# Later weight split, later panel step and two other PSUM banks in the HGRN2 stage of a hybrid encoder layer

## The edit

Three places are edited. The `hg v` tiles of the third and fourth block of tokens use banks 6 and 7, which the `early` units use too, in place of 0 and 1. On ScalarE one `split_hi` moves from before the exponential that gives `Hk` to behind it. On VectorE the call of `early` for level i+1, with its panel's low part where one is due, moves from between `rel` and `gather` of level i+1 to behind the product of level i; a panel is due in it for levels 1 and 5.

```diff
     for tb in range(TB):
-        b.add("hg v", tb, bank=(4, 5, 0, 1)[tb])
+        b.add("hg v", tb, bank=4 + tb)
     early(1)
@@ ScalarE
             do(q_lev[:, :, :], q_lev[:, :, :], ACT.Ln, bias=1.0).then_inc(s_hg_ln, 1)
             act.wait_ge(s_hg_ln, up(s_hg_ln))
-            split_hi()
             act.wait_ge(s_hg_ls_less_z, 1)
             do(Hk[:, :, :], U[:, :, :], ACT.Exp).then_inc(s_hg_key, 1)
             act.wait_ge(s_hg_key, up(s_hg_key))
+            split_hi()
@@ VectorE
             for i in range(LEVELS):
                 s = 1 << i
                 rel(i)
-                early(("hg sc", i) if i else ("hg z", 1))
+                if i == 0:
+                    early(("hg z", 1))
                 gather(i, 2 * (i - 1) + 1 if i else 2 * RW_LEVELS)
                 z, q = halves(Z, s), halves(Hq, s)
                 dve.wait_ge(s_hg_e_rel, 2 * i + 1)
                 dve.wait_ge(s_hq_in, 16)
                 tt(halves(q_lev, s)[:, :, s:], q[:, :, s:], z[:, :, s:], ALU.mult).then_inc(s_hg_lev, 1)
                 dve.wait_ge(s_hg_lev, up(s_hg_lev))
-            early(("hg sc", LEVELS))
+                early(("hg sc", i + 1))
```

## What the kernel has to compute

```python
u = h @ w_in                      # (512, 1024) @ (1024, 8448)
log_f = logaddexp(log(lb), log1p(-lb) + log_sigmoid(z))     # z = u's f columns; with one layer lb = 0
key = (1.0 - lb) * sigmoid(-z)
def chunk_step(state, (qc, kc, vc, lfc)):                   # vc = u's i columns
    b = cumsum(lfc)
    rel = where(causal, b[q] - b[k], -inf)
    scores = einsum('qd,kd,qkd->qk', qc, kc, exp(rel))
    o = scores @ vc + (qc * exp(b)) @ state
    state = exp(b_last) * state + (kc * exp(b_last - b)).T @ vc
o_b = rms_norm(o, norm_w) * silu(g)
```

## Where the time went without the edit

| | |
|---|---|
| median (range) of three runs, us | 1183.14 (1181.46 to 1186.47) |
| profiled execution, its own time / its span, us | 1183.14 / 1181.3 |
| busy share PE, PEld, DVE, ACT | 93%, 76%, 53%, 40% |
| 446 to 475 us (29 us): PE, DVE, ACT busy, us | 29.00, 22.46, 23.15 |
| 475 to 515 us (40 us): PE, DVE, ACT busy, us; granted clock | 35.37, 37.64, 25.34; 0.96 |
| 515 to 576 us (61 us): PE, DVE, ACT busy, us | 61.00, 37.12, 36.81 |

### Its profile

One profiled execution on the slowest core, in us unless ns is written; L12 is line 12 of the kernel. 1 busy time (PEld: TensorE's weight loads), 2 busy tenths in 40 slices (PEclk: granted clock), 3 DMA queues, 4 the chain that ended last, 5 costly groups with the idle time before them and its releaser, 6 DMA issues.

```text
span 1181.3 us, 18345 instructions
## 1 busy us (share of the span) xinstructions
PE 1102.9 (93%) x7721; PEld 892.6 (76%) x7721; DVE 622.5 (53%) x858; ACT 469.3 (40%) x576; POOL 28.0 (2%) x49
## 2 busy tenths in 40 slices
PE   4999999899999999999998999998999999999995
PEld 2788657778887678778776777886888888878874
DVE  4487666354553347956845559653354333243244
ACT  6332542223232357666556664363212212223222
POOL 0100000000000000001000010000000000000000
PEclk9999989999999999999999999998999999999998
DMA  9867513311011632139411186502253332232301
GB/s 344 269 211 243 161 63 112 108 55 47 12 48 55 240 99 81 55 102 325 159 65 54 55 291 225 164 33 92 87 174 127 127 108 81 98 107 72 107 1 71
DMA packets 106202, 145.44 MB, mean 123 GB/s; under 512 B 3188, under 2 KB 86376, under 8 KB 106120
## 3 DMA queue, kind: packets, MB, share of 16 engines
q1 hardware_dynamic: 92392, 107.15, 27.6%
q0 software_dynamic: 6240, 23.48, 5.8%
q10 hardware_dynamic: 7488, 13.63, 3.1%
HBM read 128.53 MB, written 15.73 MB: 122 GB/s over the span
## 4 chain that ended last, share of the span: by engine, by line
PE 72%; DVE 14%; ACT 8%; issue 3%; DMA 2%; ACTq 0%; SPq 0%; POOL 0%; DVEq 0%
PE bank L2018 71%; DVE wlo L1340 2%; DVE Z L1340 1%; ACT whi L859 1%; DVE q_lev L1340 1%; DMA qk<-early_out 1%; DMA cond<-in_ada_w 1%; DVE near L1778 1%; ACT gate_row L874 1%; ACT LX L1027 1%; DVE x L1340 1%; DVE SC L1340 0%; DVE mg L1340 0%; DVE f_tmp L1340 0%; DVE y L1343 0%
## 5 line engine op out<-in xcount | busy, mean ns | idle before, releaser
L2018 PE MATMUL bank<-hhi,whi 128*128 128x512 f32 (+1 forms) x832 | 335.3, 403 | 10.6 <-DVE hlo L1340 7.4
L2018 PE MATMUL bank<-hlo,whi 128*128 128x512 f32 (+1 forms) x832 | 325.4, 391 | 0.0
L2018 PE MATMUL bank<-hhi,wlo 128*128 128x512 f32 (+1 forms) x832 | 324.9, 390 | 0.0
L1340 DVE TENSOR_TENSOR wlo<-raw,whi 128x2048 fp32r<-128x2048 f32 (+1 forms) x80 | 170.6, 2133 | 253.8 <-ACT whi L859 252.8
L859 ACT ACTIVATE whi<-raw 128x2048 fp32r<-128x2048 f32 (+1 forms) x80 | 143.0, 1788 | 225.6 <-PE bank L2018 194.1
L2018 PEld LDWEIGHTS bank<-hhi,whi 128*128 128x128 f32 x832 | 159.8, 192 | 53.0 <-DVE hlo L1340 8.4
L2018 PEld LDWEIGHTS bank<-hhi,wlo 128*128 128x128 f32 x832 | 159.4, 192 | 33.2
L2018 PEld LDWEIGHTS bank<-hlo,whi 128*128 128x128 f32 x832 | 159.9, 192 | 30.4 <-issue 0.5
L2018 PE MATMUL bank<-whi,d_hi 128*128 128x512 f32 x160 | 63.3, 395 | 3.3 <-DVE d_lo L1340 3.3
L2018 PE MATMUL bank<-wlo,d_hi 128*128 128x512 f32 x160 | 63.1, 395 | 0.0
L2018 PE MATMUL bank<-whi,d_lo 128*128 128x512 f32 x160 | 63.1, 395 | 0.0
(11 more groups left out here) (343 smaller groups left out, 1553.1 us busy)
## 6 DMA issues: line engine op xcount, KB each, us to landing
raw<-in_w_in SPq DMA_DIRECT2D x33, 1024.0 KB, 5.5
raw<-in_f_in SPq DMA_DIRECT2D x22, 1024.0 KB, 5.1
raw<-in_ada_w SPq DMA_DIRECT2D x16, 1024.0 KB, 5.3
early_out<-gate_row ACTq DMA_DIRECT2D x52, 256.0 KB, 2.1
raw<-in_f_out SPq DMA_DIRECT2D x11, 1024.0 KB, 4.9
cond<-in_ada_w SPq DMA_DIRECT2D x8, 1024.0 KB, 10.8
sg<-early_out POOLq DMA_DIRECT2D x4, 1536.0 KB, 11.1
raw<-in_w_out SPq DMA_DIRECT2D x4, 1024.0 KB, 5.1
```

What stands on the lines that cost most here:

```text
L1340: return v.tensor_tensor(out_, a, b, op)
L2018: return t.matmul(out_, lhsT, rhs, start=start, stop=stop, skip_group_check=True)
```

## Expected

VectorE was taken to set the pace to its last level, with TensorE busy behind it. Waits of 5.3 + 1.4 + 1.4, about 8 us, gave 1191 us, 8 times in 10 between 1187 and 1195.

## Measured

Slower: a run takes 1.1% more time than it did.

The changed kernel takes 1194.84 us, the median of 5 runs (1193.88 to 1200.45), against 1183.14 us. The ratio is 1.011, with a 95% interval of 1.0079 to 1.0142: slower by 13 us by the ratio, of an interval of 9 to 17 us. Timed again beside an experiment, the ratio was 1.0077 (1.0059 to 1.0096), or 9 us.

What follows compares the result with a forecast made beforehand.

Steps and rivals of the forecast that it cites:

- VectorE sets the pace there: HGRN2 levels, 475 to 515 us: VectorE busy 37.64 of 40 us, so delaying its last level delays the end about as much.
- The late split at 5.3 us: ScalarE's split behind `Hk`: high part ready about 463.8, VectorE asks at 458.55, waits about 5.3 us; everything to last level shifts.
- The moved panel steps at 1.4 us each, 2.8 us in sum: VectorE behind the products of levels 0 and 4: each asks too early for its high part and waits 1.4 us.
- a lower clock: TensorE: more idle time could lower its clock, adding one or two us; not in the sum.
- The banks at nothing: `early` unit behind `hg v`: bank 6's eviction ends near 465.7, before the delayed panel at about 466.1; nothing added.
- The other side: ScalarE runs ahead between levels, removing both panel-step waits, and TensorE's slack takes part of the 5.3 us: about 1186 us.

## Review

### Why the prediction was right in direction and too small

**The main cause.** One weight panel's high part comes late. Moving ScalarE's split behind the exponential of `Hk` made VectorE wait 5.36 us for it and TensorE 3.92 us for the low part made from it. With this move alone the kernel took 7.2 us more (4.5 to 9.9), and the HGRN2 stage of its trace was 5.37 us longer. The moved panel steps on VectorE are the second cause: alone they cost 5.8 us (3.8 to 7.8), and 4.74 us in the stage. The three moves together lengthen the stage by 9.35 and 9.73 us in two traces, and the kernel by 9.1 us (7.0 to 11.4) in the second timing and by 13 us (9.3 to 16.8) in the first.

**VectorE sets the pace there: right up to the last level.** It was busy for 37.64 of the 40 us from 475 to 515 before. The changed kernel's waits on it add up to the stage: 5.36 for the first low part, 1.56 and 1.55 for the two others, 0.34 more at a gather, and 0.72 more ahead of the product behind the levels (2.98 against 2.26), 9.5 us in sum against 9.35 us seen. At the end of the levels the pace passes to TensorE: VectorE's last product of the queries comes 8.63 us later in the stage than before (at 81.22 in place of 72.59 us), but TensorE, which had waited for it for 0.29 us, now starts the matmuls behind it without a pause and 9.33 us later.

**The late split at 5.3 us: right in size.** The prediction let VectorE, which asked at 458.55 us, wait until the split behind `Hk` had ended, and the wait measured 5.36 us. What was incomplete is the picture that VectorE's order alone carries it. TensorE waited for the same panel for 3.92 us and then took 1.49 us longer for the two `early` units, the projection parts that stand ahead of the scores of level 0. These scores ended 0.29 us ahead of VectorE's first `gather` before (475.21 against 475.50) and 0.03 us ahead of it in the changed kernel (481.64 against 481.67). That TensorE's delay came out no longer than VectorE's was luck, as the prediction did not add it up. With the four scans moved ahead of the low part, VectorE's wait was gone and no time came back: TensorE paused for 4.43 us, its two units took 12.51 us in place of 10.97, and VectorE waited 5.04 us for the scores. Two engines wanted one panel, and each had hardly any time to spare.

The Trainium skill, in "PSUM — Partial Sum Buffer", section "Engine vs sequencer instructions", says that the queues of ScalarE and VectorE are strictly first in, first out. The traces agree: VectorE's memset and scans need nothing of the panel and stood behind its low part for those 5.36 us, and ran at once where they were put ahead of it.

**The moved panel steps at 1.4 us each, 2.8 us in sum: the step that failed, as too small.** With these steps alone the stage grew by 4.74 us, and in the two traces of the changed kernel it grew by 4.0 and 4.4 us more than with the late split alone. The waits were read rightly as waits, but were longer than 1.4 us: 1.56 and 1.85 us with these steps alone, 1.56 and 1.55 us in one trace of the changed kernel and 1.80 us each in the other. More was missed behind them: the scores of level 6 need the product of level 5, which stands behind the second wait. So TensorE's pause ahead of these scores grew from 1.53 to 3.02 us, and in the changed kernel the 64 matmuls behind it took 3.45 us in place of 2.09. VectorE's `gather` of level 6 waited 0.34 us for them, and ScalarE, whose second exponential of that level comes only behind these scores, waited 1.23 us, which put off the product behind the levels by 0.72 us. The prediction spoke of a lower clock as one or two microseconds that might come on top and left it out of its sum.

**What the clock cost: seen from TensorE.** From the start of the `hg v` block, HGRN2's first matmuls, to the first matmul behind the levels TensorE takes 73.89 us before (440.39 to 514.28) and 83.22 us after (441.25 to 524.47), 9.33 us more. Its pauses grew from 4.6 to 11.0 us, by 6.4. The rest is slower matmuls: the two `early` units behind `hg v` take 12.46 us (467.09 to 479.55) in place of 10.97 (462.15 to 473.12), and level 6 takes 1.36 us longer, 2.9 us in sum. The granted clock shows it: 0.75 from 467 to 473 us after and 0.80 from 518 to 526 us, where the kernel before had 1.00 behind the `hg v` block and about its last levels. Not all of these 2.9 us are on VectorE's path: the first part fell into time in which VectorE was late itself, and with the late split alone, where these units took 12.75 us, the stage grew by VectorE's wait and no more.

The Trainium skill, in "TensorE: Matmul & The Clock Gate", Part 1 ("The HAM clock gate"), says that the array's clock has two levels, 1.2 and 2.4 GHz, and that an idle engine falls to the lower one. The trace agrees: the first matmul behind the 3.92 us pause took 0.79 us where the same form took 0.39, and the mean granted clock from 467 to 473 us was 0.75.

**The banks at nothing: right beside the late split.** Put back in the changed kernel, they left the stage no shorter (9.80 us longer than before, against 9.35 and 9.73). Alone they give TensorE a pause of 1.54 us for ScalarE's eviction, and the stage was 0.47 us longer, while the kernel's 1.3 us (-0.2 to 3.0) is not told from zero.

**The other side, that spare time takes part of it: wrong.** ScalarE did not run ahead, because each split stands in its order behind exponentials that wait for VectorE (0.47 and 1.70 us ahead of the two moved steps), and VectorE's waits at the steps stayed. TensorE's spare time took nothing of the late split's 5.36 us: the stage grew by 5.37 us with it alone.

**The spread of the runs.** Behind the same instructions, HGRN2 began up to 4 us apart from trace to trace. With the panel steps at their measured size the sum would be 9.3 to 9.7 us, about 1193 us, which the second timing's 9.1 us bears out. The 13 us of the first timing come to 1196 us, above the range's 1195 (the median alone, 1194.84, lies just inside); the 3 to 4 us between the two are located in no trace, and their cause stays open. Spread is the likely one: two of the five runs took 1198.52 and 1200.45 us, the other three 1193.88 to 1194.84. A range that reached 4 us above a forecast of 8 us had no room for both this and a term that was short by more than a microsecond.

### What to carry to other kernels

A producer's place is priced by all its consumers: read the time at which each engine asks for the piece, and take the waits of all of them, since relieving one only uncovers the next (5.36 us of waiting came back as 5.04 us). Where engines run in fixed order, keep work that needs nothing from the other engine between the request and the use: in the kernel before, two subtractions stood between a level's product and the panel step, and there was no wait. Moving such work ahead of a wait helps only as far as no second engine waits for the same piece; here it returned nothing. When a change lengthens TensorE's pauses, put the slower matmuls behind them into the sum, not beside it.

### What the runs showed of the hardware

The time of the 64 matmuls of a level differed with the pause ahead of them. They took 2.08 to 2.09 us behind 1.53 us (the mean granted clock was 1.00 from 500 to 514 us in the kernel before) and, with the banks alone changed, behind 1.93 us. They took 3.61 us behind 2.32 us (the late split alone), 3.54 us behind 2.61 us (the kernel before, at a mean granted clock of 0.72 from 486 to 492 us), 2.99 to 3.63 us behind 3.02 us in five traces, and 3.20 to 3.68 us behind 4.12 to 4.18 us in five. So each of these longer pauses cost TensorE 0.9 to 1.6 us more than itself. The kernel before paid this at level 2 already; the change added it at level 6. Behind the 3.92 us pause the first 128x512 matmul took 0.50 to 0.80 us in four traces, where 0.39 us is its time at the full clock.

ScalarE stood idle for 4.80 us ahead of `Hk` and then spent 1.28 us on its table load, which came behind the wait and so on the path to the late split.
